# GpSimd splits half of the weights of the second block's projections 1 to 3, and half of their input

### What does this kernel compute?

```python
for l in range(DEPTH):                       # DEPTH = 2
    h = rmsnorm_2(x, g_attn[l])              # 256 x 1024
    proj = einsum('bsd,dc->bsc', h, w_in[l]) # 1024 x 2304 weights
    qa, ka, va, qb, kb, vb = split(proj, [512, 128, 128, 512, 512], axis=-1)
    # rmsnorm and rope of qa, ka, qb, kb; windowed attention with qa, ka, va;
    # differential attention with qb, kb, vb; output projection; gated ffn with a convolution
```

### What does the change do?

In projections 1, 2 and 3 every second chunk (row tiles 2, 3 and 6, 7) is split by GpSimd, high and low part both, and multiplied as three fp32r matmuls per product. GpSimd also splits the four column tiles 2, 3, 6 and 7 of the input HT2 into HTH and HTL, once per layer, after the layer's root mean squares; TensorE waits for that ahead of projection 1. GpSimd's loop over splits now takes both kinds in order.

```diff
                 def proj(j, kstep=2):
                     return token_steps(("p2", l, j), "w_in_2", l, HT2, KT, 512 * j, 512 if j < 4 else 256, low=None,
-                                       kstep=kstep)
+                                       kstep=kstep, halves=HT if 1 <= j < 4 else None)
...
                 for j in range(3):
                     steps = proj(j)
+                    if j == 1:
+                        pe.wait_ge(sem["in2_halves"], l + 1)
...
-            def split_to(m):
-                low_parts(pool, "pool", lows, m)
-
             def split_whole(m):
-                n, who = splits[m]
-                assert who == "both"
+                n, _ = splits[m]
                 width = chunks[n][2] * chunks[n][3]
                 pool.wait_ge(sem[f"w_full{n % RSLOTS}"], raw_full(n))
                 if m >= HSLOTS:
...
                 link(pool.tensor_copy(high, raw))
                 s, v = low_done(m)
                 signal(pool.tensor_tensor(low, raw, high.bitcast(F32), ALU.subtract), s, v)
-                lows[0] = m + 1
+
+            def split_to(upto):
+
+                for m in range(lows[0], min(upto, len(splits))):
+                    if splits[m][1] == "both":
+                        split_whole(m)
+                        lows[0] = m + 1
+                    else:
+                        low_parts(pool, "pool", lows, m + 1)
...
-                for m in range(split_before["gate", l, 1, 1], split_before["gate", l, 5, 1]):
-                    split_whole(m)
+                split_to(split_before["gate", l, 5, 1])
...
             for l in range(DEPTH):
                 norm_rstd(nrm, halves=l > 0)
+
+
+                wait_full(pool, ("f2d", l - 1, 1, 1) if l else ("ffd", DEPTH - 1, 1, 1))
+                for j in (1, 3):
+                    wait_freed(pool, ("hT", nrm, j))
+                    part = lambda t: t[:, 2 * j:2 * j + 2, :].rearrange("p a b -> p (a b)")
+                    link(pool.tensor_copy(part(HTH), part(HT2)))
+                    ins = pool.tensor_tensor(part(HTL), part(HT2), part(HTH).bitcast(F32), ALU.subtract)
+                    if j == 1:
+                        link(ins)
+                signal(ins, "in2_halves", l + 1)
+                split_to(split_before["p2", l, 3, 1])
                 nrm += 1
                 for g in range(DFH):
                     split_to(ahead(("do", l, g)))
```

### What does the profiler show before the change?

One profiled execution on the slowest core, in us unless ns is written; L12 is line 12 of the kernel. 1 busy time (PEld: TensorE's weight loads), 2 busy tenths in 40 slices (PEclk: granted clock), 3 DMA queues, 4 the chain that ended last, 5 costly groups with the idle time before them and its releaser, 6 DMA issues.

```text
span 1942.2 us, 26797 instructions
## 1 busy us (share of the span) xinstructions
PE 1815.6 (93%) x9937; PEld 1424.7 (73%) x9937; DVE 1195.3 (62%) x1871; ACT 869.4 (45%) x1417; POOL 234.3 (12%) x243
## 2 busy tenths in 40 slices
PE   7999998989999999999888999998899999889998
PEld 6675656669998865666477998656799864669986
DVE  6995745545667892754554566655477745546775
ACT  4224445354444412344455445345555543555553
POOL 4004213020000001414012000111200000130000
PEclk9999999999999999999999999999999999899999
DMA  5444442445565444445154666531365654135553
GB/s 157 129 137 141 131 139 99 141 114 174 157 186 179 125 128 138 140 133 172 32 166 121 191 185 189 145 100 66 113 180 164 195 153 119 55 104 166 167 190 133
DMA packets 192358, 274.59 MB, mean 141 GB/s; under 512 B 25616, under 2 KB 129540, under 8 KB 192228
## 3 DMA queue, kind: packets, MB, share of 16 engines
q1 hardware_dynamic: 191364, 269.86, 45.7%
q0 software_dynamic: 864, 3.02, 0.5%
HBM read 271.78 MB, written 1.05 MB: 140 GB/s over the span
## 4 chain that ended last, share of the span: by engine, by line
PE 81%; DVE 8%; ACT 5%; issue 3%; POOL 2%; DMA 0%; DVEq 0%; ACTq 0%; POOLq 0%
PE bank L398 43%; PE bank L396 28%; DVE WL L1146 2%; ACT WH L1414 2%; PE bank L662 1%; PE bank L583 1%; POOL WL L1146 1%; PE bank L1006 1%; PE bank L591 1%; PE bank L856 1%; ACT HTH L1414 1%; PE bank L486 1%; DVE bank L2063 1%; PE bank L709 1%; PE bank L633 1%
## 5 line engine op out<-in xcount | busy, mean ns | idle before, releaser
L1146 DVE TENSOR_TENSOR WL<-W,WH 128x1024 fp32r<-128x1024 f32 x288 | 352.9, 1225 | 226.9 <-ACT WH L1414 218.6
L1414 ACT ACTIVATE WH<-W 128x1024 fp32r<-128x1024 f32 x328 | 347.5, 1060 | 323.1 <-PE bank L398 251.4
L398 PE MATMUL bank<-HTH,WH 128*128 128x256 f32 x1536 | 439.4, 286 | 24.6 <-DVE WL L1146 14.7
L398 PE MATMUL bank<-HTH,WL 128*128 128x256 f32 x1536 | 435.2, 283 | 0.0
L398 PE MATMUL bank<-HTL,WH 128*128 128x256 f32 x1536 | 435.2, 283 | 0.0
L398 PEld LDWEIGHTS bank<-HTH,WH 128*128 128x128 f32 x1536 | 295.3, 192 | 31.3 <-DVE WL L1146 17.8
L398 PEld LDWEIGHTS bank<-HTL,WH 128*128 128x128 f32 x1536 | 295.4, 192 | 0.5 <-issue 0.5
L398 PEld LDWEIGHTS bank<-HTH,WL 128*128 128x128 f32 x1536 | 295.3, 192 | 0.0
L398 PE MATMUL bank<-WH,HTL 128*128 128x512 f32 x544 | 216.8, 398 | 0.0
L398 PE MATMUL bank<-WH,HTH 128*128 128x512 f32 x480 | 196.0, 408 | 15.6 <-POOL WL L1146 9.4
L398 PE MATMUL bank<-WL,HTH 128*128 128x512 f32 x480 | 191.2, 398 | 0.0
(11 more groups left out here) (408 smaller groups left out, 2405.5 us busy)
## 6 DMA issues: line engine op xcount, KB each, us to landing
W<-in_w_in SPq DMA_DIRECT2D x132, 512.0 KB, 3.7
W<-in_ffn_w_gate_up SPq DMA_DIRECT2D x176, 256.0 KB, 3.4
W<-in_w_up SPq DMA_DIRECT2D x176, 256.0 KB, 3.5
W<-in_ffn_w_down SPq DMA_DIRECT2D x44, 512.0 KB, 4.2
W<-in_w_down SPq DMA_DIRECT2D x44, 512.0 KB, 4.3
W<-in_w_out SPq DMA_DIRECT2D x32, 512.0 KB, 4.0
W<-in_ssm_w_glu SPq DMA_DIRECT2D x16, 512.0 KB, 3.7
W<-in_x_w_kv SPq DMA_DIRECT2D x16, 512.0 KB, 3.8
```

The lines of the kernel that those rows point to most:

```text
L398: m = pe.matmul(out, at_a(a[x]), at_b(b[y]), start=(start and i == 0), stop=(stop and i == 2), skip_group_check=True)
L1146: eng.tensor_tensor(WL[:, m % HSLOTS, 0:width], W[:, n % RSLOTS, 0:width], h, ALU.subtract)\
L1414: copy = lambda dst, src, scale=1.0: act.activation(dst, src, ACT.Copy, scale=scale)
```

### How fast was the old version?

| | |
|---|---|
| time, median of 3 | 1945.76 us (1945.71 to 1946.53) |
| profiled execution: its time, its span | 1944.08 us, 1942.2 us |
| busy PE, DVE, ACT, POOL | 1815.6, 1195.3, 869.4, 234.3 us |
| chain that ended last, by engine | PE 81%, DVE 8%, ACT 5%, issue 3%, POOL 2% |
| layer 0: projection 1 on TensorE ends | 1263.15 us |
| layer 0: VectorE ends the rotation of unit 0; the first transpose of it starts loading | 1262.47 us; 1262.56 us |
| layer 0: VectorE ends its copies after the rotation of unit 1; projection 2 ends | 1272.2 us; 1277.76 us |
| layer 1: VectorE ends the rotation of unit 0; projection 1 ends | 1609.9 us; 1612.80 us |

### What was expected?

TensorE was taken to set the pace in the second block's projections. Projections 1 and 2 lose 8.5 us, 2.8 and 9 come back: 8.5 - 2.8 - 9 = -3.3 us, so 1942.5 us, between 1935 and 1951.

### Faster or slower?

The edit hardly moved the run time (+0.29%).

The changed kernel takes 1950.17 us against 1945.03 us of the kernel before, medians of 12 executions each. The ratio is 1.0029, 95% interval 1.0016 to 1.0041: slower by 5.6 us (0.0029 x 1945), 3 to 8. So the comparison goes by places inside each layer of the second block, in one profiled execution of each kernel, counted from the layer's own first transposes of X, which the change does not touch. "Unit 0" and "unit 1" are the starts of the transposes that need VectorE's first and second rotation; the start of the differential scores ends the stage.

A forecast was written before the change was run, and what follows sets the result against it.

The forecast's parts named there:

- VectorE's standstill: Second block's rotations: two-operand VectorE operations stand still while GpSimd subtracts, 3.28 us instead of 1.22; 4 to 6 us per rotation.
- the wait for the halves in layer 0: Ahead of projection 1: the input's split halves come near 1253.7 us, projection 1 began at 1249.4, so TensorE waits some 4.3 us.
- the earlier load ahead of projection 4: Projection 3's last chunk frees its raw buffer when split; the 3.08 us wait and about 1.5 us of slow matmuls go, 9 us in both layers.
- The price of a split chunk: Projections 1 to 3: each split chunk saves 0.70 us against a raw one, 8.4 us for twelve if all on the path.
- the size of the loss beside the rotations: Transposes of unit 1 some 7 us later in layer 0, 1.5 us in layer 1; projections 1 and 2 lose 8.5 us.
- What was given back: Projection 3 keeps 1.4 us per layer, 2.8; the wait and slow matmuls at projection 4 give 9 us.
- the engine that the prediction feared: ScalarE: strongest way to the other side, its evictions keep the wait ahead of projection 4, and the time ends at 1951 us.

### Why was the prediction wrong?

**The main cause.** The change is slower by 5.6 us (ratio 1.0029, 1.0016 to 1.0041) because GpSimd's casts and subtractions read memory while VectorE rotates the queries and keys, and VectorE stands still meanwhile. TensorE waits for these rotations, and the transposes of the second one ("unit 1") came 9.4 us later in layer 0 and 7.2 us later in layer 1, 16.6 in all. In layer 1 the first rotation ("unit 0") grew from 9.97 us to 18.33. The lines give it to the hundredth: three subtractions lengthened three VectorE operations by 2.07, 2.06 and 2.02 us, three casts others by 0.78, 0.72 and 0.72, together 8.37. The same amount of GpSimd work added to the kernel before, all matmuls as they were, cost 17.5 us (ratio 1.0090). With memsets that read nothing in place of the casts and subtractions, the two-operand operations beside them took 0.69 us again, and layer 1 was 3.9 us ahead of the kernel before when its differential scores began. The total of that kernel (ratio 1.0007, 0.9993 to 1.0022) is no such clear sign, since layer 0 stayed late for a second reason, told below.

**The mechanisms were right.** The prediction named VectorE's standstill, the wait for the halves in layer 0 and, as a gain, the earlier load ahead of projection 4. All three are in the trace. The price of a split chunk (0.70 us less than a raw one) was right too.

**The failed step is the size of the loss beside the rotations.** The prediction said that two subtractions fall into each rotation, 4 to 6 us, and that the transposes of unit 1 would come 7 us later in layer 0 and 1.5 us later in layer 1, 8.5 us in all. They came 9.4 and 7.2 us later, 16.6. In layer 1, where most of the miss lies, three things were missing:
- Three splits fell into the rotation, not two. They began 4.6 and 6.4 us apart, and the rotation, once longer, let the third in: it began 4.0 us after the rotation would have ended.
- The casts stop VectorE as well, by 0.7 us each: 2.2 us of the 8.37.
- TensorE was slow behind the wait. After 6.9 us without work in layer 1 the granted clock was 0.53 of 2.4 GHz over the next 6.3 us, and eight transposes and a raw chunk took 7.4 us instead of 4.3.

For layer 1 the sum then closes: 8.4 us of longer rotation less 2.9 of slack, 3.1 of slow matmuls, less 1.4 for two split chunks, is 7.2.

**What was given back was sized well, in part by luck.** Forecast were 2.8 us from projection 3 and 9 us ahead of projection 4, 11.8 in all; from unit 1 to the differential scores the changed kernel was 5.8 and 4.8 us faster, 10.6. The wait ahead of projection 4 fell from 3.08 to 0.92 us in layer 0 and from 3.06 to 1.12 in layer 1, by the earlier load, though not directly: TensorE waits there for ScalarE to evict projection 3, and ScalarE had stood idle for the next weights just before. So the engine that the prediction feared does set this wait, but the earlier load lets it come sooner. The matmuls behind the wait fell from 5.13 and 5.26 us to 3.69, 3.0 us of the 10.6. That part is not shown to be the change's: in the five kernels with split matmuls in projection 3, two layers each, these matmuls took 3.69 us four times in ten and 5.3 us six times. With split chunks in projection 3 alone, where the rotations of units 0 and 1 were not delayed, the kernel took 1939.49 us against 1946.69 (ratio 0.9955, 0.9936 to 0.9974). So by the places the sum should have read 16.6 - 10.6 = +6.0 us and not -3.3.

**The wait for the halves was a cause behind the first.** It was there with 4.8 us in layer 0, forecast as 4.3. The forecast of 7 us for this layer is more than the 4 to 6 of VectorE alone, so the wait seems to have been added to it; but both run at the same time, and VectorE ended later, by 3.0 us. Either alone makes layer 0 late: with memsets for the splits it was still 5.4 us late at unit 0, and with GpSimd's work alone, without any wait for the halves but with four splits in the rotation, 11.0. Moving the wait behind the first chunk of projection 1 left the kernel where it was (ratio 1.0022, 1.0005 to 1.0038, and the transposes of units 0 and 1 within 0.2 us), but there TensorE waited 5.1 us at the first split chunk instead, since GpSimd starts only after the root mean squares. How layer 0 would do with its halves made earlier was not tried.

**How the page on memory bears on it.** The Trainium skill, "SBUF — State Buffer", section "Who interferes with whom", states that a VectorE instruction with two inputs in SBUF contends with a GpSimd instruction that reads SBUF and not with one that only writes it; its section "Summary: rules for kernel authors" adds that the second of the two to issue is blocked until the first has finished. The trace agrees: 2.7 us instead of 0.69 beside subtractions, 0.69 beside memsets.

### What carries over to other kernels?

Before work is put on an idle GpSimd, look at what VectorE does in the same stretch, and whether TensorE waits for it: what counted here was not GpSimd's busy time but the number of its reading operations that fell into a VectorE chain with little slack, casts included. Count them by when their inputs arrive, and let the stretched chain take in more of them. Here split chunks in projection 3 alone, where VectorE's chain was not on the path, made the kernel faster (ratio 0.9955); beside the rotations they and the wait for the halves cost 16.6 us.

### What did the runs show of the hardware?

- GpSimd memsets stop VectorE too, but other operations: beside them a two-operand operation kept its 0.69 us, while a one-operand TENSOR_SCALAR on 16 elements per partition took up to 1.0 us instead of 0.17. In the changed kernel one took 2.07 us beside a subtraction and one 0.95 beside a cast; that one, 0.78 us of the 8.37, is no proof of reading, since memsets lengthen such operations too.
- GpSimd is held up as well: a cast that began during a two-operand VectorE operation of 1.22 us took 1.77 us instead of 1.04.
- VectorE's reduction was not stopped: 1.22 us beside a cast in layer 0 of the changed kernel, as without one.
- How long TensorE stays slow behind a wait differs between runs at the same place: the first chunk of projection 4 in layer 0 took 5.13 us before, 3.69 in the changed kernel, 5.26 with projection 3 alone split, and 5.34 with only TensorE's wait for the halves moved.
